# A two-layer encoder on eight cores: the input loaded in nine parts, keys and values by standing weights, hooks moved

**Trace summary.** The page is one execution under the profiler, slowest core; times in us unless marked ns, Lnnn a source line. Parts: engine busy times, 40 slices in busy tenths (PEclk is TensorE's granted clock), DMA queues, the critical chain, the costliest instruction groups (busy, mean ns, idle before and its releaser), DMA issues.

```text
span 1236.8 us, 22535 instructions; the slowest of 8 cores (1124.5 to 1236.8 us)
## 1 busy us (share of the span) xinstructions
PE 1158.2 (94%) x10794; PEld 426.7 (35%) x10794; DVE 308.0 (25%) x343; ACT 73.0 (6%) x152; POOL 11.6 (1%) x10
## 2 busy tenths in 40 slices
PE   6999999999999999999998999999999997977774
PEld 2455533334444433333322333333333332212211
DVE  4320064454000010100100007519148078200000
ACT  1000011121000000000101000000000001100000
POOL 0003000000000000000000000000000000000000
PEclk9999999999999999999999999999999998999997
DMA  8998799989999999999999999999999999999992
GB/s 364 429 426 354 293 350 351 355 320 341 404 418 428 426 427 427 427 427 427 427 426 428 426 429 425 428 427 426 427 425 429 426 427 429 426 427 427 429 386 91
DMA packets 36091, 494.15 MB, mean 400 GB/s; under 512 B 4128, under 2 KB 4256, under 8 KB 5920
## 3 DMA queue, kind: packets, MB, share of 16 engines
q1 hardware_dynamic: 34848, 486.29, 94.2%
q10 hardware_dynamic: 1152, 6.43, 1.3%
HBM read 491.66 MB, written 1.05 MB: 398 GB/s over the span
## 4 chain that ended last, share of the span: by engine, by line
PE 79%; DMA 16%; DVE 3%; ACT 1%; SPq 0%; issue 0%; ACTq 0%
PE ps L376 72%; DMA raw<-w_stream 16%; PE ps L420 2%; DVE work L775 1%; DVE attn L778 1%; PE ps L424 1%; PE ps L422 1%; PE ps L490 1%; PE ps L452 0%; PE ps L404 0%; PE ps L462 0%; PE ps L437 0%; PE ps L477 0%; PE ps L478 0%; PE ps L463 0%; PE ps L507 0%
## 5 line engine op out<-in xcount | busy, mean ns | idle before, releaser
L376 PE MATMUL ps<-raw,own 128*32 128x512 f32 x4096 | 450.4, 593 | 5.5 <-DMA raw<-w_stream 5.5
L376 PE MATMUL ps<-raw,work 128*32 128x512 f32 x1984 | 224.7, 604 | 38.9 <-DMA raw<-w_stream 38.9
L376 PEld LDWEIGHTS ps<-raw,own 128*32 128x32 f32 x4096 | 154.0, 110 | 280.2 <-issue 271.7
L376 PEld LDWEIGHTS ps<-raw,work 128*32 128x32 f32 x1984 | 72.3, 111 | 183.2 <-issue 129.1
L376 PE MATMUL ps<-attn,own 128*32 128x512 f32 x1024 | 114.2, 599 | 1.0 <-DMA attn<-w_stream 1.0
L376 PE MATMUL ps<-raw,attn 128*32 128x512 f32 x1008 | 110.5, 592 | 0.0
L775 DVE TENSOR_TENSOR work<-attn,cols 128x1984 f32<-128x1984 f32 x32 | 71.2, 2226 | 1.1
L778 DVE TENSOR_REDUCE attn<-work 128x64 f32<-128x1984 f32 x32 | 71.0, 2220 | 1.1
L376 PEld LDWEIGHTS ps<-attn,own 128*32 128x32 f32 x1024 | 38.8, 111 | 73.4 <-issue 70.7
L376 PE MATMUL ps<-attn,work 128*32 128x512 f32 x448 | 50.2, 594 | 9.0 <-DMA attn<-w_stream 9.0
L376 PE MATMUL ps<-work,own 128*32 128x512 f32 x512 | 57.4, 592 | 1.2 <-DMA work<-w_stream 1.2
(11 more groups left out here) (133 smaller groups left out, 452.0 us busy)
## 6 DMA issues: line engine op xcount, KB each, us to landing
raw<-w_stream SPq DMA_DIRECT2D x164, 2048.0 KB, 22.9
attn<-w_stream SPq DMA_DIRECT2D x44, 2048.0 KB, 25.9
work<-w_stream SPq DMA_DIRECT2D x20, 2048.0 KB, 28.4
raw<-w_stream SPq DMA_DIRECT2D x4, 1024.0 KB, 24.9
work<-x_t SPq DMA_DIRECT2D x8, 416.0 KB, 16.9
attn<-bias_in ACTq DMA_DIRECT2D x1, 2496.0 KB, 26.5
work<-rows_in ACTq DMA_DIRECT2D x1, 1536.0 KB, 14.0
cols<-cols_in ACTq DMA_DIRECT2D x1, 1076.0 KB, 16.2
```

What stands on the lines that cost most here:

```text
L376: mm = nc.tensor.matmul(ps[TG * s:TG * s + TG, bank + i, :], stationary(j, s, g), block_of(c, STRIP * s, STRIP), start=j == 0 and onto is ...
```

**Timings so far.**

| what | value |
|---|---|
| median of 3 runs | 1232.28 us (1230.38 to 1237.25) |
| profiled execution | 1238.61 us, span 1236.8 us on core 6 |
| spans of the workers | 1226.3 to 1236.8 us |
| spans of the odd cores | 1124.5 to 1124.7 us |
| TensorE busy | 1158.2 us (94%) |
| VectorE, ScalarE busy | 308.0 us (25%), 73.0 us (6%) |
| bytes moved | 494.15 MB, 400 GB/s on the mean |
| chain that ended last | TensorE 79%, DMA 16%, VectorE 3%, ScalarE 1% |

**Computes.**

```python
def reference(x, meta_tokens, norm_g, ...):
    h = jnp.concatenate([meta, x], axis=1)
    for layer in range(DEPTH):
        hn = rms_norm(h, norm_g[layer])
        if layer % 2 == 0:
            q, k, v, gate_a, u_b, gate_b = jnp.split(hn @ w_in_ab[i], AB_SPLITS, axis=-1)
            y_a = window_attention(q, k, v, rel_bias, attn_sinks[i]) * jax.nn.silu(gate_a)
            y_b = multiscale_pool(u_b, w_pool[i], pool_scale[i]) * jax.nn.silu(gate_b)
            h = h + jnp.concatenate([y_a, y_b], axis=-1) @ w_out_ab[i]
        else:
            val, glu_gate, gate_c = jnp.split(hn @ w_in_c[i], 3, axis=-1)
            y_c = conformer_conv(val, glu_gate, ...) * jax.nn.silu(gate_c)
            h = h + y_c @ w_out_c[i]
    return rms_norm(h, final_norm_g)[:, N_META:]
```

**Change tried.**

- **Input.** Nine parts: blocks 0, 1 to 3, and then fours (`X_PARTS`). `X_BEFORE` says ahead of which transfer each is issued: the first three ahead of chunks 0, 1 and 2, the others ahead of chunks 6, 12, 16, 22, 26 and 32, for use from chunks 10, 15, 20, 25, 30 and 35. The place in SP's queue is ahead of the wait for the slot of that transfer. ScalarE issues its three tables after the squares of part 6.
- **Keys and values.** Both by standing weights: four products of a 128x128 weight with 208 moving tokens for each block, into banks 6, 7, 4 and 5. The matmuls of zeros and the tile `zero` go. The values now come out transposed: ScalarE copies them to `vT`, TensorE turns them back by token in a new hook at `ga` 5 (`values_turn`), and ScalarE scales them as before, after the second query copy.
- **Sums.** `input_sums` goes from `q` 14 to `q` 30 and from bank 5 to bank 3. In `ga` group 1 and group 2 of the first chunk wait for the copies out of banks 4 and 5 (`late`). `ga` waits for the four parts of `hown` one by one.
- **Hooks.** Those of attention in `gb` come one chunk later, the two of `gc` 1 three and two chunks later.
- **Odd cores.** `HOLD` from 51 to 53.

```diff
-HOLD = 51
+HOLD = 53
...
+X_PARTS = ((0, 1), (1, 3)) + tuple((4 * g, 4) for g in range(1, 8))
+X_BEFORE = {0: (0,), 1: (1,), 2: (2,), **{5 * g - 3 - (5 * g - 3) % 2: (g + 1,) for g in range(2, 8)}}
...
-                def x_load(g):
-                    sp.dma_start(xT[:, 4 * g:4 * g + 4, :], xt[:, 4 * g:4 * g + 4, :]).then_inc(x_loaded[g], 16)
-
-                x_load(0)
-                for i, (c, n) in enumerate(transfers()):
+                for c, n in transfers():
+                    for part_ in X_BEFORE.get(c, ()):
+                        k0, kn = X_PARTS[part_]
+                        sp.dma_start(xT[:, k0:k0 + kn, :], xt[:, k0:k0 + kn, :]).then_inc(x_loaded[part_], 16)
                     if USED_BEFORE.get(c):
                         if SLOT[c] >= ROW * PAIRS:
                             sp.wait_ge(yaT_ready, GROUPS)
                         sp.wait_ge(chunks_used, USED_BEFORE[c])
                     sp.dma_start(block_of(c, 0, n * CH), wstream[:, c:c + n, :].rearrange("p n w -> p (n w)"))\
                         .then_inc(raw_full[SLOT[c]], 16)
-                    if i < 5:
-                        x_load(i + 1)
-                    if i == 4:
-                        x_load(6)
-                        x_load(7)
...
                         for i, g in enumerate(groups):
+                            if j == 0 and i in late:
+                                pe.wait_ge(*late[i])
                             for s in range(STRIPS):
...
-                    nc.tensor.matmul(ps[:, 5, 0:KEYS], ones[:, :], sq_all[:, 0:KEYS], start=True, stop=True)
+                    nc.tensor.matmul(ps[:, 3, 0:KEYS], ones[:, :], sq_all[:, 0:KEYS], start=True, stop=True)
...
-                def nothing(bank, first):
-                    return nc.tensor.matmul(ps[:, bank, :], ones[:, :], zero[:, :].broadcast_to([P, STRIP]),
-                                            start=first, stop=not first)
...
-                        if j == 0:
-                            pe.wait_ge(ones_set, 3)
-                            nothing(6, True)
-                            nothing(7, True)
                         c = place("kv", 0, j)
                         landed(c)
-                        for kk in range(4):
-                            kb = 4 * j + kk
-                            w = block_of(c, STRIP * kk, STRIP)
-                            for b in range(2):
-                                nc.tensor.matmul(ps[:, 6, KEYS * b:KEYS * b + KEYS], w[:, P * b:P * b + P],
-                                                 xT[:, kb, :], start=False, stop=False)
-                            nc.tensor.matmul(ps[:, 7, 0:KV * HD], xT[:, kb, 0:P], w[:, KV * HD:],
-                                             start=False, stop=False)
-                            mm = nc.tensor.matmul(ps[0:KEYS - P, 7, KV * HD:], xT[:, kb, P:KEYS], w[:, KV * HD:],
-                                                  start=False, stop=False)
-                        if j == NCH["kv"] - 1:
-                            nothing(6, False)
-                            mm = nothing(7, False)
+                        for kb in range(4 * j, 4 * j + 4):
+                            for b, bank in enumerate((6, 7, 4, 5)):
+                                mm = nc.tensor.matmul(ps[:, bank, 0:KEYS], block_of(c, STRIP * (kb % 4) + P * b, P),
+                                                      xT[:, kb, :], start=kb == 0, stop=kb == KB - 1)
                         mm.then_inc(chunks_used, 1)
                     return task
+
+                def values_turn():
+                    pe.wait_ge(vT_copied, 2)
+                    pe.wait_ge(qT_ready, 2)
+                    for b in range(2):
+                        nc.tensor.transpose(ps[:, 7, P * b:P * b + P], vT[:, b, 0:P], mat("ident"))
+                        tr = nc.tensor.transpose(ps[0:KEYS - P, 7, KV * HD + P * b:KV * HD + P * b + P],
+                                                 vT[:, b, P:KEYS], mat("ident"))
+                    tr.then_inc(v_turned, 1)
...
+                            pe.wait_ge(v_ready, 1)
...
+                unit("q", 0, 0, own_x, every, ready={k0: (xg_ready, g + 1) for g, (k0, _) in enumerate(X_PARTS)},
+                     hooks={**{4 * g + 4: [keys_values(g)] for g in range(7)}, 30: [input_sums]})
...
-                unit("ga", 0, 3, own, every, free=((var_ready, 1),), ready={0: (hn_ready, 4)}, hooks={
+                unit("ga", 0, 3, own, every, free=((var_ready, 1),), late={1: (vT_copied, 1), 2: (vT_copied, 2)},
+                     ready={8 * i: (hn_ready, i + 1) for i in range(4)}, hooks={
                     2: [turn(6, q[:, 0, :], q_turned, (q_copied, 1), (kT_ready, 1))],
-                    3: [turn(7, q[:, 1, :], q_turned, (q_copied, 2), (v_ready, 1))],
+                    3: [turn(7, q[:, 1, :], q_turned, (q_copied, 2))],
+                    5: [values_turn],
                     6: [turn(6, q[:, 2, :], q_turned, (q_copied, 3), (qT_ready, 1))],
                     9: [scores(0)], 12: [probs_turn(0)], 14: [weighted_values(0)],
                     16: [scores(1)], 19: [probs_turn(1)], 21: [weighted_values(1)],
                     23: [scores(2)], 26: [probs_turn(2)], 28: [weighted_values(2)], 30: [scores(3)]})
                 unit("gb", 0, 0, own, every, free=((q_copied, 3),), hooks={
-                    1: [probs_turn(3)], 3: [weighted_values(3)],
-                    5: [scores(4)], 8: [probs_turn(4)], 10: [weighted_values(4)],
-                    12: [scores(5)], 15: [probs_turn(5)], 17: [weighted_values(5)]})
+                    2: [probs_turn(3)], 4: [weighted_values(3)],
+                    6: [scores(4)], 9: [probs_turn(4)], 11: [weighted_values(4)],
+                    13: [scores(5)], 16: [probs_turn(5)], 18: [weighted_values(5)]})
...
-                    19: [token_sums([part[:, i, :] for i in range(4)], 7, ln_mean_mm, (parts_added, 4))],
-                    23: [token_sums([part[:, i, :] for i in range(2)], 6, ln_var_mm, (squares_added, 2),
+                    22: [token_sums([part[:, i, :] for i in range(4)], 7, ln_mean_mm, (parts_added, 4))],
+                    25: [token_sums([part[:, i, :] for i in range(2)], 6, ln_var_mm, (squares_added, 2),
                                     (rms1_out, 1))]})
...
-                    nc.scalar.activation(sq[:, g % 2, :, :], xT[:, 4 * g:4 * g + 4, :], ACT.Square)\
-                        .then_inc(sq_ready, 1)
-                act.wait_ge(chunks_used, place("q", 0, 12))
-                act.dma_start(mats[:, :, :], mats_in).then_inc(mats_in_s, 16)
-                act.dma_start(cols[:, EARLY:], cols_in[:, EARLY:]).then_inc(cols_in_s, 16)
-                act.dma_start(bias, bias_in).then_inc(bias_in_s, 16)
+                    nc.scalar.activation(sq[:, g % 2, 0:n, :], xT[:, k0:k0 + n, :], ACT.Square).then_inc(sq_ready, 1)
+                    if g == 6:
+                        act.dma_start(mats[:, :, :], mats_in).then_inc(mats_in_s, 16)
+                        act.dma_start(cols[:, EARLY:], cols_in[:, EARLY:]).then_inc(cols_in_s, 16)
+                        act.dma_start(bias, bias_in).then_inc(bias_in_s, 16)
...
+                act.wait_ge(chunks_used, end("kv", 0))
+                for b in range(2):
+                    copy(vT[:, b, :], ps[:, 4 + b, 0:KEYS], vT_copied)
...
+                def queries_t(g, bank):
+                    act.wait_ge(q_turned, g + 1)
+                    copy(qT[:, g, :, :].rearrange("p b c -> p (b c)"), ps[:, bank, :], qT_ready)
+
+                queries_t(0, 6)
+                queries_t(1, 7)
+                act.wait_ge(v_turned, 1)
                 nc.scalar.activation(v[0:KEYS - P, 1, :], ps[0:KEYS - P, 7, KV * HD:], ACT.Copy,
                                      scale=rcol[0:KEYS - P, 4:5])
                 nc.scalar.activation(v[:, 0, :], ps[:, 7, 0:KV * HD], ACT.Copy, scale=rcol[:, 3:4]).then_inc(v_ready, 1)
-                for g, bank in enumerate((6, 7, 6)):
-                    act.wait_ge(q_turned, g + 1)
-                    copy(qT[:, g, :, :].rearrange("p b c -> p (b c)"), ps[:, bank, :], qT_ready)
+                queries_t(2, 6)
```

More of the change, by code:

```diff
@@ L237, in build @@
         chunks_used = sem("chunks_used")
-        x_loaded = [sem(f"x_loaded{g}") for g in range(8)]
+        x_loaded = [sem(f"x_loaded{g}") for g in range(len(X_PARTS))]
         gain_in = sem("gain_loaded")
@@ L260, in build @@
         kT_ready = sem("kT_ready")
+        vT_copied = sem("values_copied")
+        v_turned = sem("values_turned")
         v_ready = sem("v_ready")
@@ L355, in landed, with unit @@
                     pe.wait_ge(raw_full[slot], count)
-                def unit(name, k, bank, stationary, groups, free=(), hooks=(), ready=(), onto=None):
+                def unit(name, k, bank, stationary, groups, free=(), late=(), hooks=(), ready=(), onto=None):
                     hooks, ready = dict(hooks), dict(ready)
@@ L394, in input_sums @@
```

(23 more changed lines are left out.)

14 lines of the change are left out of this document (5 added, 9 removed).

**Effect.** Run time went down by 1.2%.

The changed kernel takes **1218.83 us**, the median of 4 runs (1218.42 to 1219.87), beside 1231.33 (1230.25 to 1237.25) for the kernel before in the same comparison: a ratio of 0.9881, interval 0.9836 to 0.9926. It is faster by about 1%; 1220.7 was forecast. A second comparison gave 1219.06 beside 1231.11, ratio 0.9885 (0.9837 to 0.9932). The profiled execution took 1218.54, close to the median. In some executions the cores of one die ran at a lower granted clock and took longer; all medians, ratios and counts here leave these out.

A forecast was written before the change was run, and what follows sets the result against it. TensorE was taken to bound the kernel up to some 350 us, the DMA behind it. Terms -1.0 - 3.64 - 5.1 + 0.6 - 2.4 = -11.5 us, set against the median 1232.3, gave 1220.7 us, range 1215 to 1228.

The forecast's parts named there:

- The bound: TensorE sets the pace up to some 350 us, the DMA behind it; only microseconds saved before 350 us move the end.
- The rival of the hidden gain: First stage held by DMA rather than slots, so only the `gb` wait would count: 1229.9 us, no change; chance 0.08.
- the forecast for `gc` 1: Later hooks shorten or split TensorE's 7.9 us wait for the convolution; the DMA moved 427 GB/s throughout: 0.
- Zeros and standing weights: Key and value blocks before `ga`: no matmuls of zeros -3.64 us, four standing-weight products a block -5.1 us.
- The rival that the weight loads of 190 ns set the pace: Key blocks: loads longer than the 176 ns step, so -1.3 us instead of -5.1: 1224.5 us; chance 0.10.
- The clock in the key blocks: Rival: going round four banks drops TensorE to 1.2 GHz in the key blocks, +45 us, 1266; chance 0.02.
- Values turned back: Four transposes in `ga` cost +0.6 us (0.3 to 1.2); waits for copies 0 (up to +0.5).
- `gb` hooks: One chunk later, a second chunk of 2.6 us covers TensorE's 2.4 us wait: -2.4 us (-2.0 at least).
- Late input parts: Rival, `q` 8 to 28: at landings of 45 us, six stalls of 3 us, +18 us, 1238.7; chance 0.05.
- Input: the term that was mis-sized: Start: 0.43 MB less ahead of chunks 2 and 3, which TensorE waits for: -1.0 us (0 to -2).
- Odd cores: Two more products of 21.5 us, ending near 1168 us, before the workers, moving no weights: 0.
- The rival: Tail: the odd cores' sooner end causes the late last transfer, so the median loses it: 1216.6 us; chance 0.03.

**Why the prediction was right, step by step.**

- **The bound.** Right. A microsecond of TensorE's ahead of 350 us is nearly a microsecond of the end (19.1 for 20.8), and one behind it was free up to about 12, at the one place tried. The rival of the hidden gain (1229.9) is out: undoing the key and value part alone costs 7.5. Thus the forecast for `gc` 1, nothing, was right, with 5.5 us of waiting brought back at no cost.
- **Zeros and standing weights.** From the end of chunks 2 and 3 to `ga` it was 154.26 - 24.52 = 129.74 us and is 145.66 - 24.48 = 121.18: -8.56 for the predicted -8.74. A chunk takes 5.82 us where 4 x 1.41 + 0.2 = 5.84 was worked out. The rival that the weight loads of 190 ns set the pace is out; the page's groups show as much, the loads beside the matmuls:

```profile
L411 PE MATMUL ps<-work,raw 128*128 128x208 f32 x256 | 47.2, 342 | 0.0
L411 PEld LDWEIGHTS ps<-work,raw 128*128 128x128 f32 x256 | 44.6, 190 | 6.7 <-issue 6.7
```

  256 records in 8 x 5.82 = 46.6 us are 182 ns each with the starts, less than the 190 of a load, so a load lies beside the work of its neighbours. The Trainium skill (TensorE: Matmul & The Clock Gate, section The mechanism, in the part on packing) says in its list of what overlaps that a weight load overlaps matmuls under way only where its rows of the array differ. The same section of the Trainium skill says that a load is also pulled ahead of matmuls under way when it goes to the background weight buffer. All 128 rows are loaded here each time and the loads overlap, so for this form the list does not hold, and the rows are in line with the second sentence; which buffer a load goes to they do not show.
- **The clock in the key blocks.** No fall there, over four banks: the granted clock is 1.00 on every worker from 24 to 147 us, where the key blocks lie (the 100 to 350 us that the prediction read cover only the last of them). The rival of 1266 us is out. The clock fell elsewhere, behind the wait for chunk 2, which the prediction did not have.
- **Values turned back**: 0.59 us for 0.6, and no wait for copies. (The bound of -5.8 leaves out the 0.5 that the text allows for such a wait; nothing hangs on it.) **`gb` hooks**: 2.4 for 2.4. **Late input parts**: no wait; 24.4 us at most against the lead of 42.
- **Input: the term that was mis-sized.** -1.0 was taken from 0.43 MB in front of chunks 2 and 3. They landed 1.73 us earlier, and undoing the part costs 1.8, inside the bounds of 0 and -2. Why 0.43 MB were worth more than the 1.0 us that they take at 427 GB/s is not shown. On the cores whose clock falls, 1.69 of the gain is lost again; that happens in both kernels.
- **Odd cores.** 0 was predicted for the median, and nothing here refutes it: in the kernel before the median moves by 0.9 us, within the scatter of its runs, and the changed kernel with 51 rounds is not slower (1218.57). What the longer stay goes with is the end of the late workers in the kernel before, and with them 3.5 us of the mean (ratio 0.9944 to 0.9997). The rival had the place right, but carried the 10 us of one profiled execution over to the median.

These meet in the total. At the wait for the DMA behind the first stages core 4, whose clock fell, and core 2, whose clock did not, stand at these places in the chain of waits:

```profile
623.82 32.70 DMA raw<-w_stream
```

```profile
622.11 31.98 DMA raw<-w_stream
```

Before, core 0 and core 6 are there later (no clock fell in that profile):

```profile
634.38 31.42 DMA raw<-w_stream
```

```profile
634.21 31.59 DMA raw<-w_stream
```

So the shift is -10.4 us (core 4 against core 6) to -12.3 (core 2 against core 0). Undoing the parts one by one gives 7.5 + 2.4 + 1.8 = 11.7, and the medians show 12.5 and 12.1. So the sum of -11.5 came within about a microsecond, and part of that closeness is luck: the input was taken 0.8 too small, and against it stands a fall of the clock, worth 1.69 us, which the sum lacked, on five of the eight workers in the changed kernel's two profiles (13 of 36 in the nine profiles with its start; 1 of 8 in the two of the kernel before). How much of the medians' last microsecond is the late ends of before and how much is scatter stays open.

**What to carry to other kernels.**

Find the stretch in which the slots are full and the transfer queue waits for compute: here only there did shortening compute move the end, and adding needless work in each stretch measures it. Put the first transfers so that the compute engine does not wait right behind its first chunks: here single transfers for six chunks, with one input part moved behind two of them, were worth another 2.9 us, more than the 1.8 of the input's new order. A profiled execution can stand well off its median; compare its cores before taking its end for the kernel's. And look at whether a ratio is one of means or of medians before reading a small effect from it.

**What the hardware showed that was not expected.**

- Behind TensorE's wait for chunk 2, some 2 us long, the granted clock fell to half on some cores and not on others, in both kernels, at 1.69 us each time (7.05 for 5.36); with the first six chunks in single transfers, where that wait is gone, it fell on none.
- The last weights of one worker can come some 10 us late, the DMA moving 13 GB/s meanwhile; one worker was 3 us late or more in 21 of 63 runs of the kernel before and in none of 12 with its odd cores two rounds longer. The cause is open.
- Late in the stream 10.4 us of needless work on TensorE cost nothing: 1.8 MB less in the middle, 1.8 MB more at the end.
